# A gated MLP's up projection on one Trainium2 chip: weights as they are in float32, tokens in half and quarter column tiles

## The diff under test

The up strips are no longer split. TensorE reads them from their slots in float32, for the 64 own tokens in two column halves (rows 0 to 63 and 64 to 127 of a PSUM bank, 256 columns each), and right behind them, strip by strip, for the 2 front tokens in four quarter tiles (rows 0, 32, 64 and 96 of another bank; even and odd row blocks of the strip sum apart). The front tokens are copied out by VectorE, and a matmul with `edge_pick` turns them and adds their two partial sums. The turning of a group comes behind the next group's strips. The places of the split parts become 12 more slots for strips once their last use is over, `w_hi_last` and `w_lo_last` become 4 slots after the scores, and one down strip moves ahead of the last turn. Some semaphores are merged.

```diff
 def is_native(kind, n):
-    return kind == "down" or kind == "mq"
+    return kind in ("mq", "up", "down")
...
-LATE_PARTS = 8
...
+SCORED_EXTRA = 4
+PART_EXTRA = 2 * SCORED_PARTS
...
-            def up(i, q):
-                n = SPLIT_OF[UNIT_AT["up", 4 * i + q]]
-                hi, lo = part(True, n), part(False, n)
-                parts_wait(pe, n)
+            def up_strip(i, k):
+                u = UNIT_AT["up", 4 * i + k // 2]
+                pe.wait_ge(slot_loaded[SLOT[u]], 16 * LOADS[u])
+                return slot(u)[:, k % 2 * 512:(k % 2 + 1) * 512]
+
+            def up_own(i, q):
+                if q == 0 and i >= 2:
+                    pe.wait_ge(up_evac, i - 1)
+                if i == 0:
+                    pe.wait_ge(ln_out[1], q + 1)
                 for k in (2 * q, 2 * q + 1):
-                    cs = slice((k % 2) * 512, (k % 2 + 1) * 512)
-                    for t, (x, w) in enumerate([(in_hi, hi), (in_hi, lo), (in_lo, hi)]):
-                        if i == 0 and k == 2 * q and t == 2:
-                            pe.wait_ge(in_lo_done[1], q + 1)
-                        mm = pe.matmul(ps[0:NQ, UP_BANKS[i % 2], :], x[:, k, 0:NQ], w[:, cs],
-                                       start=(k == 0 and t == 0), stop=(k == KT - 1 and t == 2))
-                mm.then_inc(split_used, 1)
+                    w = up_strip(i, k)
+                    for h in range(2):
+                        mm = pe.matmul(ps[OWN * h:OWN * (h + 1), UP_BANKS[i % 2], 0:256], x1[:, k, HALO:NQ],
+                                       w[:, 256 * h:256 * (h + 1)], start=(k == 0), stop=(k == KT - 1),
+                                       skip_group_check=True)
+                if q == 3:
+                    mm.then_inc(own_done, 1)
+
+            def up_edge(i, q):
+                if i == 0 and q == 0:
+                    pe.wait_ge(vec_zeroed, 2)
+                if i >= 1 and q == 0:
+                    pe.wait_ge(edge_evac, i)
+                for k in (2 * q, 2 * q + 1):
+                    w = up_strip(i, k)
+                    for h in range(2):
+                        r = 32 * (2 * h + k % 2)
+                        mm = pe.matmul(ps[r:r + HALO, EDGE_BANK, 0:256], x1[:, k, 0:HALO], w[:, 256 * h:256 * (h + 1)],
+                                       start=(k < 2), stop=(k >= KT - 2), skip_group_check=True)
+                mm.then_inc(direct_used, 1)
...
-                for j in range(4):
-                    mm = pe.transpose(ps[:, UP_T_BANKS[j // 2][i % 2], j % 2 * NQ:(j % 2 + 1) * NQ],
-                                      up_out[:, i % 2, j * P:(j + 1) * P], ident[0:NQ, 0:NQ])
+                by_turn = [ps[:, UP_T_BANKS[g][i % 2], 0:2 * NQ].rearrange("p (j q) -> p j q", j=2) for g in range(2)]
+                for g in range(2):
+                    pe.transpose(by_turn[g][:, :, HALO:NQ], up_out[:, i % 2, g * P:(g + 1) * P], ident[:, :])
...
+                pe.wait_ge(edge_evac, i + 1)
+                for g in range(2):
+                    mm = pe.matmul(by_turn[g][:, :, 0:HALO], edge_out[:, i % 2, g * P:(g + 1) * P], edge_pick[:, :],
+                                   start=True, stop=True, skip_group_check=True)
...
             for i in range(GROUPS):
                 for q in range(4):
-                    if q == 0 and i >= 2:
-                        pe.wait_ge(up_evac, i - 1)
-                    if i == 0:
-                        pe.wait_ge(in_hi_done[1], q + 1)
-                    up(i, q)
-                    if q == 1 and i >= 1:
-                        turn_up(i - 1)
+                    up_own(i, q)
+                    up_edge(i, q)
                 if i == 0:
                     keep_residual()
+                if i >= 1:
+                    turn_up(i - 1)
                 if i >= DOWN_LAG:
                     for j in range(2):
                         down(2 * (i - DOWN_LAG) + j).then_inc(direct_used, 1)
+            down(2 * (GROUPS - DOWN_LAG)).then_inc(direct_used, 1)
             turn_up(GROUPS - 1)
-            for i in range(2 * (GROUPS - DOWN_LAG), FT - 1):
+            for i in range(2 * (GROUPS - DOWN_LAG) + 1, FT - 1):
                 down(i).then_inc(direct_used, 1)
...
             for c in range(4):
                 gain_pair(1, c)
-                low_pair(1, c)
-            split_lows(FIRST_UP + 5, FIRST_UP + LATE_PARTS)
+            vec.wait_ge(ln_rows[1], 2)
+            vec.memset(ps[:, EDGE_BANK, 0:256], 0.0).then_inc(vec_zeroed, 1)
+
+            def keep_edges(i):
+                vec.wait_ge(direct_used, direct_through("up", 4 * i + 3))
+                if i >= 2:
+                    vec.wait_ge(up_turned, i - 1)
+                vec.tensor_scalar(edge_out[:, i % 2, :], ps[:, EDGE_BANK, 0:256],
+                                  col(COL_VALID), None, ALU.mult).then_inc(edge_evac, 1)
```

More of the change, by code:

```diff
@@ L115 @@
 FIRST_WO, FIRST_MV, FIRST_MO = [split_index(kind, 0) for kind in ("wo", "mv", "mo")]
-FIRST_UP = sum(1 for u in SPLIT_UNITS if u < UNIT_AT["up", 0])
 VALUES_END = [split_index("v", 3) + 1, split_index("v", 7) + 1]
@@ L119 @@
 SCORED_PARTS = 6
-LATE_PARTS = 8
-EARLY_SCORED = 11
-AFTER_SCORES = -1
 def place_parts():
@@ L130, in place_parts @@
     for n in range(N_SPLIT):
[L131 to L136, removed]
+        choices = range(PARTS if n < N_EARLY else SCORED_PARTS)
         since = {p: max([m for m in range(n) if places[m] == p], default=-1) for p in choices}
@@ L142, in place_parts @@
         else:
-            free.append(0 if p < PARTS else N_EARLY if p < SCORED_PARTS else AFTER_SCORES)
+            free.append(0 if p < PARTS else N_EARLY)
         places.append(p)
@@ L159, with part_of_slot @@
 EXTRA = 4
+SCORED_EXTRA = 4
 LATE_EXTRA = 4
+PART_EXTRA = 2 * SCORED_PARTS
+FIRST_SCORED = RING + EXTRA
+FIRST_LATE = FIRST_SCORED + SCORED_EXTRA
+FIRST_PART = FIRST_LATE + LATE_EXTRA
+N_SLOTS = FIRST_PART + PART_EXTRA
+SCORED_AFTER = ("wo", 7)
 LATE_AFTER = ("mo", 3)
+LAST_USE = [max(n for n in range(N_SPLIT) if PART_AT[n] == p) for p in range(SCORED_PARTS)]
+def part_of_slot(s):
+    return (s - FIRST_PART) % SCORED_PARTS
 def released_at(u):
@@ L170, in released_at @@
         return UNIT_AT["mk", UNITS[u][1]]
-    return SPLIT_UNITS[max(n - (PARTS if n < N_EARLY else LATE_PARTS), 0)]
+    return SPLIT_UNITS[max(n - (PARTS if n < N_EARLY else SCORED_PARTS), 0)]
 def place_units():
@@ L189, in place_units @@
         if UNITS[u] == LATE_AFTER:
-            free += [(UNIT_AT["mv", 3], RING + EXTRA + n, -2) for n in range(LATE_EXTRA)]
+            free += [(UNIT_AT["mv", 3], FIRST_LATE + n, -2) for n in range(LATE_EXTRA)]
+            free += [(SPLIT_UNITS[LAST_USE[part_of_slot(n)]], n, -4) for n in range(FIRST_PART, N_SLOTS)]
+        if UNITS[u] == SCORED_AFTER:
+            free += [(UNIT_AT["wo", 5], FIRST_SCORED + n, -3) for n in range(SCORED_EXTRA)]
     return slot, before
@@ L271 @@
 UP_T_BANKS = [[0, 1], [2, 3]]
+EDGE_BANK = 5
 DOWN_BANK = 4
@@ L296, in build_layer @@
         scaled_ident = sb("scaled_ident", [P, P])
+        edge_pick = sb("edge_pick", [P, 2 * HALO])
         head_ones = sb("head_ones", [P, P])
@@ L345, in build_layer @@
         k_low.close()
-        w_hi_last = sb("w_hi_last", [P, LATE_PARTS - SCORED_PARTS, STRIP], F32R)
-        w_lo_last = sb("w_lo_last", [P, LATE_PARTS - SCORED_PARTS, STRIP], F32R)
+        scored_extra = sb("scored_extra", [P, SCORED_EXTRA, STRIP])
         extra = sb("extra", [P, EXTRA, STRIP])
[L350 to L353, removed]
+        split_parts = ExitStack()
+        w_hi_more = sb("w_hi_more", [P, SCORED_PARTS - PARTS, STRIP], F32R, split_parts)
+        w_lo_more = sb("w_lo_more", [P, SCORED_PARTS - PARTS, STRIP], F32R, split_parts)
+        w_hi = sb("w_hi", [P, PARTS, STRIP], F32R, split_parts)
+        w_lo = sb("w_lo", [P, PARTS, STRIP], F32R, split_parts)
+        split_parts.close()
+        part_extra = sb("part_extra", [P, PART_EXTRA, STRIP])
         in_hi = sb("in_hi", [P, KT, NX], F32R)
@@ L385, in build_layer @@
         gelu = bias_rows[:, c1:c2].rearrange("p (s g q) -> p s g q", s=2, g=2)
-        up_out = tab[:, 0:2, :]
+        up_out = tab_rows[:, 0:SEQ].rearrange("p (s k) -> p s k", s=2)
+        edge_out = tab_rows[:, SEQ:2 * SEQ].rearrange("p (s k) -> p s k", s=2)
         weighted_hi = weighted[:, 0:2 * KT * NQ].rearrange("p (k q) -> p k q", k=KT)
@@ L403, in build_layer @@
         mean_var, ln_var_col, rstd_col = small[:, 12:14], small[:, 14:15], small[:, 15:16]
-        slot_loaded = [sem(f"slot_loaded{s}") for s in range(RING + EXTRA + LATE_EXTRA)]
+        slot_loaded = [sem(f"slot_loaded{s}") for s in range(N_SLOTS)]
         first_half_loaded = [sem(f"first_half_loaded{n}") for n in range(2)]
-        first_half_hi = [sem(f"first_half_hi{n}") for n in range(2)]
-        first_half_lo = [sem(f"first_half_lo{n}") for n in range(2)]
+        first_half_hi = sem("first_half_hi")
+        first_half_lo = sem("first_half_lo")
```

(150 more changed lines are left out.)

23 lines of the change are left out of this document (removed).

## What the kernel has to compute

```python
def conv_glu_ffn(x, w_up, conv_w, conv_b, w_down):
    u = x @ w_up                                   # 512 x 1024 @ 1024 x 5632
    u = lax.conv_general_dilated(u, conv_w, window_strides=(1,), padding=((CONV_WIDTH - 1, 0),),
                                 dimension_numbers=('NWC', 'WIO', 'NWC'),
                                 feature_group_count=2 * D_FF) + conv_b
    g, val = jnp.split(u, 2, axis=-1)
    return (jax.nn.gelu(g) * val) @ w_down
...
x = layer_norm(ALPHA * x + conv_glu_ffn(x, w_up[l], conv_w[l], conv_b[l], w_down[l]), ln3_g[l], ln3_b[l])
```

## Baseline

| | before |
|---|---|
| time, median of 3 runs | 322.05 us |
| span of the profiled execution (slowest core, core 5) | 318.9 us |
| spans of the 8 cores | 317.7 to 318.9 us |
| granted TensorE clock of the cores | 0.992 to 0.997 |
| TensorE busy | 307.8 us (97%) |
| VectorE busy | 204.4 us (64%) |
| ScalarE busy | 171.6 us (54%) |
| GpSimd busy | 23.8 us (7%) |
| chain that ended last: TensorE | 91% |
| of it, up projection (L1073) | 20% |
| of it, down projection (L1102) | 6% |
| bytes moved by DMA | 74.91 MB, 235 GB/s over the span |

### Profiler output for the unedited kernel

How to read it: one execution, slowest core, us unless ns; L and a number is a source line. 1 busy time by engine, 2 the same in 40 slices (tenths; PEclk the granted TensorE clock), 3 DMA queues, 4 the chain that set the end, 5 groups by cost and what they waited for, 6 DMA issues and landing times.

```text
span 318.9 us, 4820 instructions; the slowest of 8 cores (317.7 to 318.9 us)
## 1 busy us (share of the span) xinstructions
PE 307.8 (97%) x1749; PEld 212.5 (67%) x1749; DVE 204.4 (64%) x422; ACT 171.6 (54%) x311; POOL 23.8 (7%) x21
## 2 busy tenths in 40 slices
PE   8999999999999999998999999999899999999991
PEld 7778878566777777665369999976565555555530
DVE  3621343796969568796014447798799999877243
ACT  3653122675466344560125558574599977776240
POOL 0039900600000000000000000000000000000000
PEclk9999999999999999999999999999999999999997
DMA  7999987297200042479999970999999999999801
GB/s 161 299 294 358 330 309 201 91 319 263 66 0 2 0 134 67 132 236 274 309 344 325 352 273 20 290 306 340 335 345 349 300 307 344 347 341 332 269 0 33
DMA packets 21302, 74.91 MB, mean 235 GB/s; under 512 B 2517, under 2 KB 2645, under 8 KB 20957
## 3 DMA queue, kind: packets, MB, share of 16 engines
q1 hardware_dynamic: 20538, 71.29, 69.0%
q10 hardware_dynamic: 741, 3.32, 3.4%
HBM read 74.32 MB, written 0.27 MB: 234 GB/s over the span
## 4 chain that ended last, share of the span: by engine, by line
PE 91%; DVE 5%; issue 2%; ACT 1%; POOL 0%; DVEq 0%; POOLq 0%; ACTq 0%
PE ps L1073 20%; PE ps L683 14%; PE ps L703 11%; PE ps L742 9%; PE ps L1102 6%; PE ps L945 5%; PE ps L873 4%; PE ps L1005 4%; PE ps L661 3%; PE ps L780 2%; PE ps L989 2%; PE ps L956 2%; PE ps L795 2%; PE ps L820 2%; PE ps L654 1%
## 5 line engine op out<-in xcount | busy, mean ns | idle before, releaser
L1148 ACT ACTIVATE w_hi<-ring 128x1024 fp32r<-128x1024 f32 x51 | 53.4, 1060 | 30.4 <-PE ps L683 8.9
L1469 DVE TENSOR_TENSOR w_lo<-ring,w_hi 128x1024 fp32r<-128x1024 f32 x45 | 55.0, 1244 | 9.7 <-ACT w_hi L1148 9.1
L683 PE MATMUL ps<-x_hi,w_hi 128*128 128x512 f32 x64 | 26.2, 410 | 0.1
L703 PE MATMUL ps<-w_hi,x_hi 128*128 128x512 f32 x64 | 25.9, 405 | 0.0
L683 PE MATMUL ps<-x_hi,w_lo 128*128 128x512 f32 x64 | 25.0, 391 | 0.0
L703 PE MATMUL ps<-w_hi,x_lo 128*128 128x512 f32 x64 | 25.0, 391 | 0.0
L683 PE MATMUL ps<-x_lo,w_hi 128*128 128x512 f32 x64 | 25.0, 391 | 0.0
L703 PE MATMUL ps<-w_lo,x_hi 128*128 128x512 f32 x64 | 25.0, 390 | 0.0
L1228 ACT ACTIVATE prob_rows<-prob_rows,neg_max 66x512 f32<-66x512 f32 x20 | 14.3, 717 | 13.7 <-DVE neg_max L1599 13.7
L1401 ACT ACTIVATE bias_rows<-ps,cols 128x64 f32<-128x64 f32 x44 | 15.1, 405 | 10.2 <-PE ps L1082 10.1
L1528 DVE TENSOR_TENSOR k_lo<-ps,k_hi 128x512 fp32r<-128x512 f32 x8 | 5.5, 692 | 21.9 <-ACT k_hi L1154 21.9
(11 more groups left out here) (246 smaller groups left out, 668.2 us busy)
## 6 DMA issues: line engine op xcount, KB each, us to landing
ring<-stream SPq DMA_DIRECT2D x97, 512.0 KB, 10.9
extra<-stream SPq DMA_DIRECT2D x19, 512.0 KB, 13.4
prob_rows<-stream SPq DMA_DIRECT2D x6, 512.0 KB, 13.4
forget_rows<-stream SPq DMA_DIRECT2D x6, 512.0 KB, 13.7
x_raw<-x_window SPq DMA_DIRECT2D x8, 256.0 KB, 7.7
ring<-stream SPq DMA_DIRECT2D x4, 256.0 KB, 8.1
mem_t<-mem_cols ACTq DMA_DIRECT2D x1, 1024.0 KB, 10.9
mem_tok<-mem_rows ACTq DMA_DIRECT2D x1, 1024.0 KB, 15.8
```

Of the source, the lines that this page charges most:

```text
L683: mm = pe.matmul(ps[:, bank, :], w[:, rows], x[:, k, :], start=(k == 0 and t == 0), stop=(k == KT - 1 and t == 2))
L703: mm = pe.matmul(ps[:, tok, :], x[:, 2 * q + k, ts], w[:, cs], start=(q == 0 and k == 0 and t == 0), stop=(q == 3 and k == 1 and t == 2))
L1148: act.activation(part(True, n), slot(u), ACT.Copy).then_inc(part_hi, 1)
L1469: vec.tensor_tensor(part(False, n), slot(u), part(True, n).bitcast(F32), ALU.subtract)\
```

## Forecast, written ahead of the run

TensorE was taken to bound the kernel where the change acts. Strips +2, width changes gone -2.4, new trips +4.4, start +0.5 and end +0.5 us summed to +5 us: 327 us, in 8 of 10 cases between 317 and 336 us.

## On the chip

The kernel now needs 3.7% more time.

| | before | after |
|---|---|---|
| time, median of 4 runs | 322.11 us | 333.79 us |
| ratio, 95% interval | | 1.0366 (1.0322 to 1.0411) |
| span of the profiled execution | 318.9 us (core 5) | 331.7 us (core 7) |
| spans of the 8 cores | 317.7 to 318.9 us | 328.7 to 331.7 us |
| TensorE busy | 307.8 us (97%) | 318.2 us (96%) |

The kernel became 11.7 us slower. VectorE and ScalarE lost 43 and 44 us of work, and none of it shows in the time. The granted clock of the cores is as before (0.993 to 0.998, before 0.992 to 0.997), so the clock is not the reason; TensorE is busy for 10.4 us more.

The account below looks back on a forecast made before the run.

Parts of the forecast that it names:

- The price of the new matmuls decides; VectorE and ScalarE are off the chain: Up projection, 225.3 to 312 us: only matmuls on the chain of waits; splitting 44 strips lies off it; no separate size.
- The strip: Up projection: own tokens 0.93 us plus front tokens 0.5 us, 1.43 us against 1.38 us, +2 us over 44 strips.
- The guess of 0.1 us a trip: Up strips: 44 trips between half and quarter tiles, guessed at 0.1 us each, +4.4 us.
- the prediction's own reading: Kernel before: full to half tiles and back costs 0.27 us, from 2.93 against 2.75 and 1.87 against 8 x 0.222 us.
- Nine changes from full to half tiles go, -2.4 us: Tile width changes: nine from full to half and back, together 0.27 us each, disappear, -2.4 us.
- Start and end: Start: input rounding goes, -0.4 us, front tokens wait for clearing, +0.9 us; end: three down strips cover too little, +0.5 us.
- The strongest way to the other side: Up strips: half and quarter tiles overlap without draining, 1.33 us a strip, about 318 us; chance of faster 0.30.

## Review

### Why the prediction had the direction and the range but not the size

The forecast was 327 us, between 317 and 336 us, slower; 333.79 us was measured. It said +5 us, and it was +11.7 us: less than half of the effect. Before the change the kernel took 322.11 us.

**The main cause.** TensorE was the bound before and after, and its new way of doing the up projection takes longer in two places of nearly the same size. The strips went from 62.4 to 67.4 us (+5.0 us; 66.4 us of it on the chain, and 1.0 us of own tokens that ran ahead of the first wait). Their streaming alone became cheaper (1.29 us a strip against 1.38 us, about -4 us), and 1.6 us of older changes of width went. But the way from half to quarter tiles costs 0.11 us 44 times and the way back to own tokens 0.15 us 33 times, together 10 us. The turns of the 11 groups went from 3.0 to 7.8 us (+4.8 us), 0.71 us each where most took 0.24 us. The rest is about +0.5 us at the start and +0.5 us at the end. That is 10.8 us in this stage; the remaining 0.9 us between the medians was not traced to a cause.

**"The price of the new matmuls decides; VectorE and ScalarE are off the chain": right.** They lost 43 and 44 us of work and the kernel became slower all the same.

**The step that failed: the turn of a group had no term in the sum at all.** Before, four transposes of 66 columns took 0.24 us in most groups. Now there are two transposes of 128 columns (0.37 us) and two float32 matmuls that turn the front tokens (0.34 us for 4 records). With those two matmuls left out the kernel took 330.23 us (ratio to before 1.0253, 1.0184 to 1.0321), and the 0.34 us were gone from the chain with nothing in their place: 11 x 0.34 = 3.8 of the 4.8 us. The other 1.0 us is in the transposes, which now stand behind narrower tiles; the one turn that stood behind half tiles before took 0.40 us too. The four records move 4 columns each, but each has 128 stationary columns to load first, and these loads start 0.11 us apart. Four records of the last layer norm that move 2 columns each, but load 64 in half tiles, start their loads within 0.06 us in all, so the load sets the step and not a fixed price of a small record. The Trainium skill's page "TensorE: Matmul & The Clock Gate", section "LDWEIGHTS (loading the stationary operand)", says that a load's time goes with its columns, P/1.2 ns for P of them; that would be 107 ns for 128, and the trace agrees with its 0.11 us. It does not hold for the transposes: four of them, each with 128 stationary columns, took 0.24 us, 0.06 us each. There the measurement decides; why they are cheaper was not tested.

**The strip: nearly right in its sum, by luck.** The prediction had own tokens at 0.93 us, front tokens at 0.5 us and 0.1 us for the change of width, 1.53 us; the trace shows 1.55 us. All its terms for the strips add up to +4.0 us, and +5.0 us was measured. But the streaming is cheaper and the change dearer than that, and the two errors cancel. With the same matmuls and the front tokens behind a whole group, four strips took 3.45 us for the own and 1.84 us for the front tokens, 0.86 us and 0.43 to 0.54 us each, and the kernel 324.04 us: 33 changes less brought 9.7 us, of which about 1 us came from waits at the start. The streaming was put too high because the rows it was read from, 24 float32 records of the down projection in 5.33 us and 16 of the residual in 1.02 us, each contain one change from full to half tiles: without it a down record takes 0.215 us in place of 0.222 us (4 more of them add 2.73 - 1.87 = 0.86 us) and the 16 residual records 0.87 us. The guess of 0.1 us a trip was to be had from rows: a change from full to half and back cost 0.27 us before by the prediction's own reading and 0.33 us with the down record at 0.215 us, and the new one measures 0.15 + 0.11 = 0.26 us.

The Trainium skill's page "TensorEngine Tiling (Array Packing)", section "Key Properties", says that changing the tiling mode, not just the tile, drains TensorE. The trace agrees that such a change costs time: with front tokens in half tiles, in the same place and the same other bank, the own tokens fell from 1.01 to 0.86 us (that kernel took 341.41 us, because the front tokens then stream twice as long). The same page's "Theoretical Speedup" gives up to 4x for a small dimension of at most 32 against 2x for at most 64; the trace bears out the factor of two between them, 0.43 us against 0.86 us for the same streaming.

**"Nine changes from full to half tiles go, -2.4 us": wrong in the main.** The own tokens now are half tiles and follow the residual or a down projection without a loss (0.86 us). But the turn is of full width, stands in front of the down strips, and these still take 1.87 us for 8 records. What went from the strips was the 0.18 us behind the residual and eight down projections, 1.6 us in all and not 2.4 us, and 1.0 us of it came back in the turn, as said above.

**Start and end: right.** At the start the clearing of the front tokens' bank held TensorE for 0.8 us and the rounding of the input went, +0.5 us in all (predicted +0.9 - 0.4 us). At the end the last gate held it for 0.3 us, and the stretch became 0.5 us longer (predicted +0.5 us).

**The strongest way to the other side did not happen.** It was that half and quarter tiles overlap and a strip falls to its streaming alone. The streaming is even cheaper than it assumed (1.29 against 1.33 us), but the changes of width cost their 0.26 us. TensorE would also have stopped being the bound not far below: with all front tokens left out the kernel took 309.58 us, with TensorE waiting for strips from 260 us on while the transfers ran at 326 to 348 GB/s. The 2 front tokens of 66 cost 24 us of the 333.8 us, and that sum is already cut by the transfers.

### What to carry to other kernels

Price a column tiling by its changes of width, not by its tiles: read from the kernel before what one trip between widths costs (here about 0.3 us, from full to half tiles and back), count the trips that the new loop makes, and put work of one width together (here once a group in place of once a strip, -9.7 us). When a price is read from a row, look first whether the row begins with a change of width. List every instruction that the diff touches on the engine that bounds, small ones too: two matmuls of 4 columns cost 0.34 us a group, as much as two fifths of a strip's own tokens, because their price is the load of the stationary side (0.11 us from load to load). When two engines off the chain lose more than 40 us each and the bounding one gains instructions, only the latter shows in the time.

### What the runs showed of the hardware

- A change between column tiles of half and quarter width costs TensorE 0.11 us on the way to quarters (0.54 against 0.43 us) and 0.15 us on the way back (1.01 against 0.86 us), and the way from full to half 0.15 us (3.60 against 3.45 us), with no wait in between.
- Four quarter tiles of two stationary columns run side by side: 8 float32 records of 256 columns in 0.43 us, half of what half tiles take (0.86 us).
- Alternating between two PSUM banks strip by strip cost nothing that the trace shows: own tokens took 0.86 us a strip with it and without it. Nor did the loads of 64 stationary columns: records of 256 moving columns took half the time of those of 512 (0.108 against 0.215 us).
- Float32 records with 128 stationary and 4 moving columns started their loads 0.11 us apart; four records with 64 stationary and 2 moving columns in half tiles started theirs within 0.06 us in all. A transpose with 128 stationary and 66 moving columns took 0.06 us.
